# An eighth slot in the weight ring of a two-block transformer kernel, beside a smaller GpSimd descriptor scratch

**Profile.** How to read it: one execution, slowest core, us unless ns; L and a number is a source line. 1 busy time by engine, 2 the same in 40 slices (tenths; PEclk the granted TensorE clock), 3 DMA queues, 4 the chain that set the end, 5 groups by cost and what they waited for, 6 DMA issues and landing times.

```text
span 3027.5 us, 30666 instructions
## 1 busy us (share of the span) xinstructions
PE 2678.8 (88%) x13271; PEld 1587.8 (52%) x13271; DVE 786.1 (26%) x1623; ACT 495.8 (16%) x1009; POOL 55.5 (2%) x85
## 2 busy tenths in 40 slices
PE   8999999989999999999988888987999996666665
PEld 6668887668885445444433332432556883222322
DVE  2525402153512544333112010111344312000001
ACT  0620001040003012122112111112111222000001
POOL 1000000000002000000000000001100000000000
PEclk9999999999999999999999999999999997777777
DMA  7675447436447211211115999999522335999996
GB/s 250 211 265 154 152 151 252 145 129 199 157 148 187 84 56 56 70 67 58 70 70 234 422 421 421 421 421 347 123 84 97 112 125 239 421 421 421 421 421 267
DMA packets 201017, 663.79 MB, mean 219 GB/s; under 512 B 13426, under 2 KB 58784, under 8 KB 151604
## 3 DMA queue, kind: packets, MB, share of 16 engines
q1 hardware_dynamic: 192912, 641.90, 55.4%
q0 software_dynamic: 7776, 19.88, 3.1%
q10 hardware_dynamic: 196, 0.06, 0.0%
HBM read 660.67 MB, written 9.57 MB: 221 GB/s over the span
## 4 chain that ended last, share of the span: by engine, by line
PE 69%; DMA 23%; DVE 4%; ACT 3%; issue 1%; DVEq 0%; SPq 0%
PE ps L461 39%; DMA ring<-in_w_e 23%; PE ps L482 7%; PE ps L999 6%; PE ps L606 5%; PE ps L508 2%; PE ps L954 1%; PE ps L565 1%; PE ps L980 1%; PE ps L852 1%; PE ps L581 1%; PE ps L874 1%; ACT normed L1769 1%; PE ps L807 1%; PE ps L820 1%
## 5 line engine op out<-in xcount | busy, mean ns | idle before, releaser
L461 PE MATMUL ps<-normed,ring 128*128 128x256 f32 (+1 forms) x3456 | 942.9, 434 | 21.1 <-ACT normed L1769 13.5
L999 PE MATMUL ps<-ring,arena 128*32 128x256 f32 (+1 forms) x4608 | 640.8, 538 | 213.2 <-DMA ring<-in_w_e 206.8
L461 PEld LDWEIGHTS ps<-normed,ring 128*128 128x128 f32 x3456 | 658.4, 192 | 285.5 <-issue 213.6
L999 PEld LDWEIGHTS ps<-ring,arena 128*32 128x32 f32 (+1 forms) x4608 | 205.5, 135 | 628.8 <-DMA ring<-in_w_e 324.1
L461 PE MATMUL ps<-arena,ring 128*128 128x256 f32 (+1 forms) x832 | 255.1, 464 | 6.5 <-DVE small L1110 6.5
L1191 DVE COPY arena<-ps 128x256 f32<-128x256 f32 (+1 forms) x152 | 79.8, 529 | 606.6 <-PE ps L461 284.7
L482 PE MATMUL ps<-ring,normed 128*128 128x512 f32 x512 | 222.1, 592 | 0.0
L461 PEld LDWEIGHTS ps<-arena,ring 128*128 128x128 f32 x832 | 157.5, 191 | 95.3 <-issue 73.8
L606 PE MATMUL ps<-arena,ring 128*128 128x256 f32 x704 | 158.1, 389 | 8.6 <-DVE arena L1243 8.6
L482 PEld LDWEIGHTS ps<-ring,normed 128*128 128x128 f32 x512 | 96.6, 190 | 117.9 <-issue 117.8
L606 PEld LDWEIGHTS ps<-arena,ring 128*128 128x128 f32 x704 | 137.6, 196 | 29.1 <-DVE arena L1243 9.4
(11 more groups left out here) (222 smaller groups left out, 1789.2 us busy)
## 6 DMA issues: line engine op xcount, KB each, us to landing
ring<-in_w_e SPq DMA_DIRECT2D x384, 1024.0 KB, 15.4
ring<-in_w_in SPq DMA_DIRECT2D x56, 1024.0 KB, 6.7
ring<-in_w_ada SPq DMA_DIRECT2D x48, 1024.0 KB, 6.2
ring<-in_ffn_w_up SPq DMA_DIRECT2D x88, 512.0 KB, 6.6
ring<-in_ffn_w_down SPq DMA_DIRECT2D x22, 1024.0 KB, 5.0
ring<-in_dil_w_qkv SPq DMA_DIRECT2D x18, 1024.0 KB, 7.9
ring<-in_sb_w_qkv SPq DMA_DIRECT2D x12, 1024.0 KB, 12.6
ring<-in_w_branch SPq DMA_DIRECT2D x12, 1024.0 KB, 7.4
```

The costliest lines, as they stand in the source:

```text
L461: ins = mm(o[:, 0:n], slots[k // 4][:, k % 4, f * P:(f + 1) * P], src[:, k, 0:n], start=k == 0, stop=k == kts - 1)
L999: ins = mm(o[w * g:w * g + w, 0:cols], lhs(2 * c + j), slot[:, j, g * cols:(g + 1) * cols], start=c == 0 and j == 0, stop=c == KT // 2 - 1 ...
```

**Old kernel.**

- time, median of 3: 3026.32 us (3024.77 to 3029.03)
- time of the profiled execution: 3029.25 us
- its span: 3027.5 us
- TensorE busy: 2678.8 us, 88%
- VectorE, ScalarE, GpSimd busy: 786.1, 495.8, 55.5 us
- chain that ended last: TensorE 69%, DMA of expert weights 23%
- moved: 663.79 MB, mean 219 GB/s

**Computes.**

```python
def ec_moe(h, w_r, w1, w3, w2):                  # h: 1 x 256 x 1024
    cap = max(1, EC_CAPACITY * n // N_EXPERTS)   # 32 tokens an expert
    aff = jax.nn.softmax((h @ w_r), axis=-1)
    gate, idx = lax.top_k(jnp.swapaxes(aff, 1, 2), cap)
    xin = jax.vmap(lambda hb, ib: hb[ib])(h, idx)
    hid = silu(einsum('becd,edf->becf', xin, w1)) * einsum('becd,edf->becf', xin, w3)
    ye = einsum('becf,efd->becd', hid, w2) * gate[..., None]
    return jax.vmap(lambda yb, ib: zeros.at[ib.reshape(-1)].add(yb.reshape(-1, D)))(ye, idx)
```

**Modification.** NSLOT goes from 7 to 8, which adds a slot of 8 KB a partition and one semaphore, and shifts the chunks among the slots. The SBUF scratch in which GpSimd's transfers put their descriptors is set to 8192 in place of the default, which is twice that.

```diff
-NSLOT = 7
+NSLOT = 8
...
-    nc = bacc.Bacc("TRN2", target_bir_lowering=False, num_devices=1)
+    nc = bacc.Bacc("TRN2", target_bir_lowering=False, num_devices=1, dynamic_dma_scratch_size=8192)
```

**Effect.** The edit hardly moved the run time (-0.43%).

The changed kernel takes 3015.05 us (median of 7 runs, 3011.97 to 3019.28) against 3027.21 us before (7 runs): a ratio of 0.9957, 95% interval 0.9947 to 0.9967. That is 12.2 us less, where a gain of 5.1 us was forecast. The profiled execution took 3013.38 us, with a span of 3011.6 us.

The account below looks back on a forecast made before the run. The prediction took the weight stream, with full DMA engines, to bound the two expert stages, the only place depth matters. One chunk of head start in each saves 5.06 us: 3026.3 - 5.1 = 3021.3 us, range 3018.5 to 3025.0.

Parts of the forecast that it names:

- No other weight shows up as a cause: Idle time ahead of the ring's expert matmuls: 206.8 of 213.2 us ended with expert-weight transfers, so depth matters only there.
- In the rest TensorE has its weights already: Outside the two expert stages, issuing weight chunks earlier buys nothing.
- A slot is worth one chunk time a stage, as head start: Two expert stages: one more 1024 KB chunk lands before each, saving 2.51 and 2.55 us, 5.06 us in all.
- A longer wait for each transfer, not a faster stream: Expert stages: the 15.4 us to landing is about six queued chunks; a seventh lengthens each wait, not the stream's speed.
- The halved scratch costs nothing: GpSimd's bias reads: nothing waits for them; the slower risk was 3041 us, with slower by over 0.2% given 0.05.
- The range: Whole kernel: 3018.5 to 3025.0 us, with perhaps 1 or 2 us more gain where a full ring stops the stream.

**Why the prediction was wrong.**

The prediction was 3021.3 us, from a head start of one chunk in each of two expert stages. The measured time is 3015.05 us, below its range of 3018.5 to 3025.0. The main cause of the 12.2 us is another kind of place in which the weight ring runs dry: three stretches in which TensorE uses twelve 1 MB chunks of `w_ada` (modulation weights of the second block) in a row, more than the ring holds. They were 8.2 us shorter together (75.7 to 67.5 us in the pair of traces). The two expert stages gave 5.2 us (941.6 to 936.4 us).

- **"No other weight shows up as a cause": this step failed.** The prediction let the ring's depth matter in the two expert stages alone. It went by the idle time ahead of the expert matmuls, which the profile puts down to transfers, and took the want of any other releaser for the want of any other wait for weights. So the w_ada stretches, 8.2 us, stood in the sum at nothing. TensorE waited 7.8 us in four pieces ahead of the `w_ada` product, which the profile shows as "issue", with no releaser; with the eighth slot the list of waits has no such line. In the code, TensorE waits there for two chunks and for a free bank one after another ahead of the product. The Trainium skill ("Perfetto Trace Analysis", Identifying Dependency Chains) says that an instruction that waits on several engines may have its further waits on separate semaphore instructions ahead of it. That fits the waits of 2.50, 2.56 and 2.41 us here that no releaser explains; no run here shows those instructions by themselves. What the trace did show was DMA engines at 95 to 106% of their time in those stretches, and one gap of about a chunk's transfer time in each of the three. The Trainium skill ("Perfetto Trace Analysis", Optimization Strategy) says that the same gap repeating for a stretch of the kernel can mean too few buffers; here it did, though the gap came only once in each stretch: with six chunks ahead the gaps were two a stretch and 15.1 us in all.
- **"In the rest TensorE has its weights already": failed for the same reason.** With eight slots in SBUF, but only seven chunks ahead in those three stretches, the kernel took 3022.75 us. That is 7.0 us more than the 3015.8 us of the changed kernel (its ratio of 0.9957 times the 3028.83 us that the kernel before took beside this run). With six ahead there it took 3029.89 us, 7.1 us more again.
- **A slot is worth one chunk time a stage, as head start: right.** 2.51 + 2.55 = 5.06 us were forecast for the expert stages and 5.2 us are read from the pair of traces. The kernel with eight chunks ahead everywhere but in the w_ada stretches, 3022.75 us, was still 6.1 us faster than the kernel before. Held to seven ahead in the expert stages alone, it took 3019.73 us, 3.9 us above those 3015.8 us, though the intervals of the two ratios overlap. The same rule sizes the missed part: in the middle of the three stretches the stream ran at 383, 360 and 370 GB/s, at which 1024 KB take 2.74, 2.91 and 2.83 us, 8.5 us in all against 8.2 measured. With those in the sum, the forecast would have been 3026.3 - 5.1 - 8.5 = 3012.7 us, 2.4 us under the measured 3015.05 us.
- **A longer wait for each transfer, not a faster stream: right.** The time to landing of an expert chunk rose from 15.4 to 17.9 us, and the rates of the two stages stayed as they were, 417 and 412 GB/s before, 417 and 413 GB/s after.
- **The halved scratch costs nothing: right.** Eight slots with the halved scratch, but never more than seven chunks ahead, took 3028.64 us, a ratio of 0.9998 (0.9989 to 1.0006) to the kernel before. The bias reads of GpSimd land in a median of 7.8 us, as in 7.7 before.
- **The range** allowed 1 or 2 us of further gain, where a full ring stops the stream for a moment. It had no room for a whole kind of stretch left out, and a gain of over 0.2% was given a chance of 0.30; the measured one is 0.4%.

How the twelve chunks run dry is read from the first stretch of the kernel before. TensorE wanted the eleventh and twelfth chunk 17.2 us after its first `w_ada` product (204.4 less 187.2 us), and could start on them after 19.7 us (206.9). With the eighth slot they were wanted after 16.7 us and there at once, the stream having been one chunk further. Two single groups of six `w_ada` chunks, fewer than the ring holds, took 34.8 and 21.7 us to the next weight product (line 461) both before and after. A stretch of 25 us is a third of a slice of the page, so neither its full DMA engines nor its waits stand out there.

**What to carry to other kernels.**

In this kernel a deeper ring gave one chunk time for every stretch that emptied it, 22 to 26 us long or 470 us, and nothing where only six chunks were used in a row. So count the stretches in which the consumer outruns the stream for more chunks than the ring holds: look in windows of 20 to 30 us for full DMA engines together with an idle consumer, not in the page's slices. Read idle time without a releaser ahead of an instruction that uses loaded data as a possible wait for that data, above all when its length is that of one transfer. And to see which stage a depth is for, keep the memory as it is and limit the issuing engine's lead stage by stage.

**What the runs showed of the hardware.**

- The DMA engines were as full with `w_ada` chunks as with expert chunks but moved less: 360 to 383 GB/s at a share of 1.00 to 1.05, against 421 GB/s at 1.01 in the middle of the first expert stage. A `w_ada` chunk is made of rows of 2 KB in SBUF and in DRAM, and from 190 to 200 us of the kernel before 3.85 MB went in 1943 packets; an expert chunk has 8 KB a partition in one piece, and from 1700 to 1720 us 8.41 MB went in 1154 packets. That the row length is the reason was not tried.
- A wait of 2.5 us on TensorE could be followed by the lower of its two clock levels, 1.2 GHz. In the second w_ada stretch of the kernel before, the 16 `w_ada` matmuls behind the wait of 2.56 us took 3.43 us, with a granted clock of 0.50 from 472.7 to 474.5 us; in the first stretch, with a granted clock of 1.00, the 16 behind the wait of 2.50 us took 1.92 us. The Trainium skill ("TensorE: Matmul & The Clock Gate", Part 1: The HAM clock gate) says that the gate is set by how busy the engine has been of late; the lower clock behind a wait agrees, and the first stretch shows that a wait need not bring it. Here it cost nothing: the second stretch took 24.66 us with it and 24.68 us without it (in the kernel with seven chunks ahead in w_ada alone, granted clock 1.00). With the clock up, TensorE waited 1.51 us ahead of the next product; with the clock down, the slower matmuls filled that time and the wait was 0.01 us.
